# Sampled attention over cached keys: the keys turned by VectorE in 32 by 32 blocks instead of by TensorE

**Trace summary.** One profiled execution on the slowest core, in us unless ns is written; L12 is line 12 of the kernel. 1 busy time (PEld: TensorE's weight loads), 2 busy tenths in 40 slices (PEclk: granted clock), 3 DMA queues, 4 the chain that ended last, 5 costly groups with the idle time before them and its releaser, 6 DMA issues. The chain is left out here.

```text
span 3970.6 us, 65048 instructions
## 1 busy us (share of the span) xinstructions
PE 3517.1 (89%) x21092; PEld 2636.2 (66%) x21092; DVE 1636.8 (41%) x3074; ACT 1347.9 (34%) x2380; POOL 446.6 (11%) x683
## 2 busy tenths in 40 slices
PE   6999699985799999989999785999978999769998
PEld 5888588863455555555555475788856767558887
DVE  3222311323344444444454265433335676643333
ACT  3111211102233333333333243333335666632322
POOL 0000000101022222222222244000000000000000
PEclk9999899977799999999999887999989999879999
DMA  5323522445577777767776587333334343142221
GB/s 153 110 107 129 176 102 101 136 94 162 163 227 232 224 235 217 243 210 237 236 226 202 161 283 248 122 127 126 111 128 173 122 123 127 57 168 90 90 90 54
DMA packets 381103, 627.47 MB, mean 158 GB/s; under 512 B 124121, under 2 KB 182402, under 8 KB 380803
## 3 DMA queue, kind: packets, MB, share of 16 engines
q1 hardware_dynamic: 339026, 487.55, 38.2%
q0 software_dynamic: 41792, 136.48, 10.9%
HBM read 488.67 MB, written 135.22 MB: 157 GB/s over the span
## 5 line engine op out<-in xcount | busy, mean ns | idle before, releaser
L1654 PEld LDWEIGHTS att_samp_ps_t<-att_tables_ident,att_samp_k_ring 128*128 128x128 f32 x2048 | 237.7, 146 | 278.1 <-issue 227.7
L123 PE MATMUL in_ps_z<-in_w_hi,in_u_hi 128*128 128x512 f32 x952 | 374.6, 393 | 42.5 <-DVE in_w_lo L157 42.5
L1654 PE MATMUL att_samp_ps_t<-att_tables_ident,att_samp_k_ring 128*128 128x128 f32 x2048 | 338.3, 290 | 80.5 <-DVE att_samp_kt L1458 45.2
L1250 POOL DMA_DIRECT2D att_samp_v_ring<-cache_v x512 | 274.9, 537 | 976.5 <-issue 973.2
L125 PE MATMUL in_ps_z<-in_w_hi,in_u_lo 128*128 128x512 f32 x952 | 373.1, 392 | 0.0
L124 PE MATMUL in_ps_z<-in_w_lo,in_u_hi 128*128 128x512 f32 x952 | 373.0, 392 | 0.0
L1342 ACT COPY att_samp_kt<-att_samp_ps_t 128x512 f32<-128x512 f32 x256 | 149.8, 585 | 497.7 <-PE att_samp_ps_t L1654 497.0
L1458 DVE COPY att_samp_kt<-att_samp_ps_t 128x512 f32<-128x512 f32 x256 | 176.3, 688 | 291.4 <-PE att_samp_ps_t L1654 286.5
L1608 PE MATMUL att_fox_ps_o<-att_fox_prob,att_fox_v_one 128*65 128x512 f32 (+3 forms) x640 | 287.7, 533 | 3.8 <-ACT att_fox_prob L1311 3.8
L1407 DVE TENSOR_REDUCE att_fox_part_max<-att_fox_ps_n 128x1 f32<-128x512 f32 (+2 forms) x320 | 195.1, 610 | 125.6 <-PE att_fox_ps_n L1575 116.4
L123 PEld LDWEIGHTS in_ps_z<-in_w_hi,in_u_hi 128*128 128x128 f32 x952 | 180.6, 190 | 81.3 <-issue 29.0
(11 more groups left out here) (376 smaller groups left out, 7020.5 us busy)
## 6 DMA issues: line engine op xcount, KB each, us to landing
att_samp_v_ring<-cache_v POOLq DMA_DIRECT2D x512, 256.0 KB, 3.8
att_samp_k_ring<-cache_k SPq DMA_DIRECT2D x512, 256.0 KB, 3.5
tail_a_hi<-a_hi SPq DMA_DIRECT2D x34, 512.0 KB, 5.8
tail_a_lo<-a_lo SPq DMA_DIRECT2D x34, 512.0 KB, 6.1
in_w_stage<-w_in_even SPq DMA_DIRECT2D x64, 256.0 KB, 6.6
lru_u_hi<-u_hi SPq DMA_DIRECT2D x8, 2048.0 KB, 7.9
lru_u_lo<-u_lo SPq DMA_DIRECT2D x8, 2048.0 KB, 13.2
in_x<-x SPq DMA_DIRECT2D x17, 512.0 KB, 3.8
```

The lines of the kernel that those rows point to most:

```text
L123: pe.matmul(out, act_hi, w_hi, start=start, stop=False)
L1250: pool.dma_start(v_ring[:, p, g, :], row(io["cache_v"], page)).then_inc(vp_in[y], 16)
L1654: last = pe.transpose(ps_t[:, a * PAGE:(a + 1) * PAGE], k_ring[:, n % 2, p, a * P:(a + 1) * P], ident[:, :])
```

**Starting point.**

- runs: 3967.52, 3968.7, 3961.97 us; median 3967.52
- profiled execution, span: 3970.6 us; no time of its own is listed beside the span
- busy in the span: TensorE 3517.1 us (89%), VectorE 1636.8 (41%), ScalarE 1347.9 (34%), GpSimd 446.6 (11%)
- matmul and weight-load instructions: 21092 each
- granted TensorE clock, mean: 0.941
- `attention`: opening, seven steps with keys, last step: 153.7, 1113.6, 97.2 us

**Reference program.**

```python
def fox_sample(q, k, v, logf, k_past, v_past, logf_past):
    rel = lax.cumsum(lp, axis=1, reverse=True) - lp
    cn = jnp.cumsum(logf, axis=1).transpose(0, 2, 1)
    s_past = jnp.einsum('bqhd,bkhd->bhqk', q, k_past) * scale
    s_past = s_past + cn[..., None] + rel.transpose(0, 2, 1)[:, :, None, :]
    ...
    p = jax.nn.softmax(jnp.concatenate([s_past, s_new], axis=-1), axis=-1)
    o = jnp.einsum('bhqk,bkhd->bqhd', p[..., :P], v_past)
    return o + jnp.einsum('bhqk,bkhd->bqhd', p[..., P:], v)
```

**Change tried.** Keys. GpSimd gathers a whole group at once by an indirect DMA: partition 32n + i of `k_ring` gets four consecutive keys (4i to 4i+3) of page n, 8 KB in one piece, 1 MB in all. The ring holds two groups with one semaphore each. VectorE turns each half of a group (two slots, 1024 columns) in 32 x 32 blocks straight from SBUF to `kt`, so that partition 32n + d holds dimension d of page n. TensorE, ScalarE and the bank take no part. The row numbers come from small index tables that are made in sample retention and kept in `samp_rows_now`.

Scores. `samp_q_blocks` holds the queries block-diagonal over the four pages of a group. A group takes 16 matmuls of 32 x 128: 8 heads times two halves of 32 dimensions.

The rest follows from the layout. Bias rows, exponents (two of 256 columns instead of one of 512, stored in the order that the values need), the copy after `s_flip` (now on ScalarE) and the weighing (16 matmuls of 16 x 128 into one accumulator) change shape. The maximum of a query over its four quarters now goes over TensorE and back (`s_peak`, `s_peak_turn`, `s_negate`, `s_back`, `s_stat`), and the joining at the end of a step is shorter (`s_invert`, `s_rows`). New scores and flips use parts of `samp_ps_t`. The value loads move from GpSimd's queue to SP's. The "page" spacing in `merge` is gone. The core of the diff follows, in this order: the list of the samples' work, SyncE's loads, GpSimd's gathers, ScalarE's and VectorE's copies and transposes, TensorE's matmuls and waits, the host's arrays.

```diff
+                    out.append((0.5, "s_turn", n, 0))
                 if v and n == 0:
-                    out.append((0.45, "s_flip", 0))
+                    out += [(0.45, "s_flip", 0), (0.2, "s_flip_new")]
+                if k and n == 0:
+                    out.append((0.5, "s_score_new"))
                 if k:
-                    out.append((0.45, "s_turn", n, 2))
+                    out.append((0.5, "s_turn", n, 1))
                     if n:
                         out.append((1.0, "s_score", n - 1))
                 if v:
                     out.append((1.0, "s_weigh", c, y))
-                if k and n == 0:
-                    out.append((0.3, "s_score_new"))
                 if k:
-                    out.append((0.45, "s_turn", n, 3))
                     if n and y == 0:
                         out.append((0.0, "s_keep", c - 1))
...
             if v:
-                out += [(0.2, "s_weigh_new"), (0.1, "s_move")]
+                out.append((0.2, "s_weigh_new"))
             if k:
-                out += [(1.0, "s_score", NKG - 1), (0.3, "s_keep", NVC - 1)]
+                out += [(1.0, "s_score", NKG - 1), (0.6, "s_keep", NVC - 1), (0.8, "s_top", NVC - 1), (0.5, "s_peak")]
             if v:
-                out += [(0.3, "s_moved"), (0.6, "s_pick")]
+                out.append((0.0, "s_move"))
             if k:
-                out += [(0.6, "s_top", NVC - 1), (0.4, "s_negate")]
+                out += [(0.5, "s_peak_turn"), (0.3, "s_negate")]
             if v:
-                out += [(0.4, "s_share"), (0.6, "s_rows")]
+                out.append((0.3, "s_invert"))
             if k:
-                out.append((0.3, "s_exp", 1, 0))
+                out += [(0.5, "s_back"), (0.4, "s_stat"), (0.5, "s_exp", 1, 0)]
+            if v:
+                out.append((0.6, "s_rows"))
...
-            def s_turn(t, i, par, n, p):
-                b = t + 1
-                if static(b, NB - 2) and n + 2 >= NKG:
+            for y in range(2):
+                load_pages(0, 0, y)
+
+            def s_weigh(t, i, par, c, y):
+                if last_head(t) and c + 1 >= NVC:
                     return
-                sp.wait_ge(*s_turned.at(b, n * KG + p))
-                load_page(b, n + 2, p)
+                sp.wait_ge(*s_weighed.at(t, 2 * c + y))
+                sp.sem_inc(sp_passed, 1)
+                if c + 1 < NVC:
+                    load_pages(t, c + 1, y)
+                else:
+                    load_pages(t + 1, 0, y)
...
+            def gather(b, par, n):
+
+                pool.indirect_dma_start(k_ring[:, n % KR, :], None, io["cache_k"],
+                                        bass.IndirectOffsetOnAxis(ap=rows_now[:, par, n:n + 1], axis=0)).then_inc(kp_in[n % KR], 16)
 
...
+            def s_turn(t, i, par, n, p):
+                b, bpar = t + 1, 1 - par
+                if p == 0 or (static(b, NB - 2) and n + KR >= NKG):
+                    return
+                pool.wait_ge(*k_turned.at(b, n))
+                if n + KR == NKG:
+                    pool.wait_ge(*rows_kept.at(b + 1))
+                pool.sem_inc(pool_passed, 1)
+                if n + KR < NKG:
+                    gather(b, bpar, n + KR)
+                else:
+                    gather(b + 1, par, n + KR - NKG)
 
...
-            def s_turn(t, i, par, n, p):
-                if p % 2:
-                    return
-                b = t + 1
-                act.wait_ge(*s_turned.at(b, n * KG + p))
-                if p == 0:
-                    act.wait_ge(*s_scored.at(b, n - 2))
-                act.copy(kt[:, n % 2, :, p * PAGE:(p + 1) * PAGE], ps_t[:, :].rearrange("p (a k) -> p a k", a=PAIRS)).then_inc(k_even.sem, 1)
...
+            def s_flip(t, i, par, c):
+                act.wait_ge(*flipped.at(t, c))
+                act.wait_ge(*s_weighed.at(t, 2 * (c - 2) + 1))
+                act.copy(by_quarter(prob_t[:, c % 2, :]), ps_t[:, :].rearrange("p (x n q) -> p x n q", n=SLOTS, q=NS)).then_inc(flip_kept.sem, 1)
...
             def s_turn(t, i, par, n, p):
-                if p % 2 == 0:
-                    return
+
                 b = t + 1
-                dve.wait_ge(*s_turned.at(b, n * KG + p))
+                if p == 0:
+                    dve.wait_ge(kp_in[n % KR], 16 * (b * (NKG // KR) + n // KR + 1))
+                    dve.wait_ge(*s_scored.at(b, n - 2))
+                two = SLOTS // 2
+                ins = dve.transpose(kt[:, n % 2, :, :].rearrange("p c (s i) -> p s c i", s=SLOTS)[:, p * two:(p + 1) * two],
+                                    k_ring[:, n % KR, p * two * W:(p + 1) * two * W])
                 if p == 1:
-                    dve.wait_ge(*s_scored.at(b, n - 2))
-                dve.tensor_copy(kt[:, n % 2, :, p * PAGE:(p + 1) * PAGE], ps_t[:, :].rearrange("p (a k) -> p a k", a=PAIRS)).then_inc(k_odd.sem, 1)
+                    ins.then_inc(k_turned.sem, 1)
...
-            def s_flip(t, i, par, c):
-                dve.wait_ge(*flipped.at(t, c))
-                dve.wait_ge(*s_weighed.at(t, 2 * (c - 2) + 1))
-                dve.tensor_copy(prob_t[:, c % 2, 0:KG * P], ps_t[:, :]).then_inc(flip_kept.sem, 1)
...
-                pe.wait_ge(*k_even.at(b, n * (KG // 2) + 1))
-                pe.wait_ge(*k_odd.at(b, n * (KG // 2) + 1))
-                for a in range(PAIRS):
-                    last = pe.matmul(ps_s[2 * R * a:2 * R * (a + 1), :], q_bd[:, bpar, y, a, :], kt[:, y, a, :],
-                                     start=False, stop=y == 1, skip_group_check=True)
+                pe.wait_ge(*k_turned.at(b, n))
+                for g in range(2):
+                    for half in range(2):
+                        for h in range(SLOTS):
+                            at, block = g * G // 2 + y * PAGE, 2 * (SLOTS * g + h) + half
+                            last = pe.matmul(ps_s[h * QUAD:(h + 1) * QUAD, at:at + PAGE], q_blk[:, bpar, block, :], kt[:, y, block, :],
+                                             start=False, stop=y == 1 and half == 1, skip_group_check=True)
                 last.then_inc(s_scored.sem, 1)
...
             def s_flip(t, i, par, c):
 
                 pe.wait_ge(*s_exped.at(t, c))
-                pe.wait_ge(*page_bank_read(t, "s_flip", (c,)))
+                pe.wait_ge(*flip_kept.at(t, c - 1))
+                if c == 1:
+                    pe.wait_ge(*new_kept.at(t))
+                    if not last_head(t):
+                        pe.wait_ge(*new_biased.at(t + 1))
                 pe.sem_inc(pe_passed, 1)
-                for p in range(KG):
-                    last = pe.transpose(ps_t[:, p * P:(p + 1) * P], prob_s[:, c % 2, p * PAGE:(p + 1) * PAGE], ident[:, :])
+                for x in range(KG):
+                    last = pe.transpose(ps_t[:, x * P:(x + 1) * P], prob_s[:, c % 2, x * PAGE:(x + 1) * PAGE], ident[:, :])
                 last.then_inc(flipped.sem, 1)
...
-                for p in range(2 * y, 2 * y + 2):
-                    for g in range(2):
-                        for a in range(PAIRS):
-                            strip, at = slice(2 * R * a, 2 * R * (a + 1)), p * P + 2 * R * a + R * g
-                            last = pe.matmul(ps_v[strip, g, :], prob_t[:, c % 2, at:at + 2 * R], v_ring[:, p, g, a * P:(a + 1) * P],
-                                             start=c == 0 and p == 0, stop=c == NVC - 1 and p == KG - 1 and g == 1, skip_group_check=True)
+                for p in range(KG):
+                    for a in range(PAIRS):
+                        at = p * P + (a // 2 * 2 + y) * QUAD + a % 2 * 2 * NS
+                        last = pe.matmul(acc[a * QUAD:a * QUAD + 2 * NS, :],
+                                         prob_t[:, c % 2, at:at + 2 * NS],
+                                         v_ring[:, y, p, a * P:(a + 1) * P], start=c == 0 and y == 0 and p == 0, stop=False, skip_group_check=True)
                 last.then_inc(s_weighed.sem, 1)
...
             def s_flip_new(t, i, par):
-                if not last_head(t):
-                    pe.wait_ge(*new_biased.at(t + 1))
                 pe.wait_ge(*new_exped.at(t))
+                pe.wait_ge(*flip_kept.at(t, 0))
                 pe.sem_inc(pe_passed, 1)
-                pe.transpose(flip_at, prob_new[:, :], ident[:, :]).then_inc(new_flipped.sem, 1)
+                for g in range(2):
+                    last = pe.transpose(flip_at[:, g, :], prob_new[:, g, :], ident[:, :])
+                last.then_inc(new_flipped.sem, 1)
...
+            def s_peak_turn(t, i, par):
+                b, bpar = t + 1, 1 - par
+                pe.wait_ge(*s_topped.at(b))
+                pe.wait_ge(*flip_kept.at(t))
+                pe.sem_inc(pe_passed, 1)
+                pe.transpose(ps_t[0:2, 0:P], top_s[:, bpar, :], ident[:, :]).then_inc(peak_turned.sem, 1)
+
+            def s_back(t, i, par):
+                b = t + 1
+                pe.wait_ge(*neg_made.at(b))
+                pe.wait_ge(*closing.at(t, 0))
+                pe.sem_inc(pe_passed, 1)
```

(8 more changed lines are left out.)

406 lines of the change are left out of this document (213 added, 193 removed).

**After the run.** The kernel now needs 7.1% less time.

The changed kernel takes **3686.28 us** (median of four runs, 3679.39 to 3690.23), where the kernel before has 3968.11 (four runs). The ratio is 0.9295, 95% interval 0.928 to 0.9311: faster by 7%. The forecast was 3636, its range 3572 to 3775. It saved 282 us where the forecast had 332.

A forecast was written before the change was run, and what follows sets the result against it. TensorE was taken to bound the seven heads with keys. From 3970.6 us, 288 saved in those heads and 45 in the opening, plus 1 in the last head, gave 3638.6 profiled, about 3636 as median; range 3572 to 3775.

The forecast's parts named there:

- term 1: Heads with keys: TensorE loses all 256 key transposes, 40.7 us busy a head, and 6.9 of waits before them.
- Scores (0): Heads: 16 score matmuls of 128 columns per group cost the same 1.06 us as 4 of 512, so no change.
- Small work (+1.6): TensorE, per head: new keys' scores from 4 to 16 matmuls and three more single transposes add 1.6 us.
- The new wait (+1.2): TensorE, per head: s_flip_new waits for ScalarE's copy of the bank it shares with s_flip, adding 1.2 us.
- VectorE (85): VectorE, per head: loses key and flip copies, gains 32 transposes at 1.20 us; busy goes from 75.2 to 85 us.
- It fits, barely: Heads: a VectorE transpose pair of 2.4 us fits between fox reductions coming every 3.0 us, hidden beside TensorE.
- Gathers and the opening: 1 MB gathers land in 8.4 us alone, 11.6 with V traffic, not bounding heads; opening 109 us against 154, saving 45.
- GpSimd was not held up: Rival for the heads: VectorE transposes delay GpSimd's gather issue by 2.4 us; head 131, total 3744 us, chance 0.16.
- The VectorE rival: Heads: transposes take 2.29 us, VectorE busy 120 a head and the bound; head 135, total 3768 us, chance 0.11.
- The starving ring: Key gathers: the ring of two starves from landings of 17.2 us on; slower than before, total 4158 us, chance 0.05.
- the dear scores: Heads: the 16 score matmuls do not overlap, 2.4 us instead of 1.06 a group; total 3799 us, chance 0.04.
- Term 7: V loads move to SP, load unchanged; ScalarE loses 18.7 us, gains 4.7 for flips and about 2 for exponents; no bound.

The follow-up runs named there:

- half gathers: Changed kernel with new flip and new scores behind the first weighing, plus each key gather cut into two of 512 KB: 3675.74 us, ratio 0.9271.
- the later flip: Changed kernel with new flip and new scores behind the first weighing: 3679.01 us; the same with value pages released in two halves: 3678.58 us.

**Why the forecast was right, and where it was wrong.**

Direction, order and range were right; the sum was 50 us too hopeful. In the trace the stages of `attention` explain 51: 7 × (126.1 − 118.0) = 57 in the heads, less 4 for an opening that was shorter than forecast and 1.5 for the last head, which became 0.5 us shorter instead of 1 longer. The profiled execution as a whole is only 39 above the 3638.6 forecast for it, because its part outside `attention` took 2593.5 us where the kernel before had 2606.1. The change hardly touches that part; in the repeat of the changed kernel it took 2598.4, so some of this is spread between executions.

1. **The transposes (term 1): the step that failed.** "284.6/7 = 40.7 us busy" was taken off a busy time of 146.7. The first is a row of a group, whose records overlap those of its neighbours; the second is the engine's, in which overlaps count once. The engine's busy time fell by 28.5 (about 29 without the new small work), and putting as many transposes back added 27.7. The rows had it: they sum to 1366.3 over 1027.1. With 30.6 the same sum gives 146.7 − 30.6 + 1.6 = 117.7 busy against 118.2 measured. A second error ran the other way and cancelled part of the first. The forecast kept the busy share of before, 92.2%, and so left 118.0 − 107.6 = 10.4 us idle in a head; measured are 7.9, a share of 93.8%. With 117.7 busy and the same share the head would have been forecast at 117.7/0.922 + 1.2 = 128.9, longer than the 126.1 measured. With the transposes at 30.6 the forecast would thus have been 3 us too long a head; had only the idle time been right, it would have been 11 too short. That it was 8 too short is in part luck.
2. **Scores (0)**: right, 121.1 for 121.7.
3. **Small work (+1.6)**: somewhat high. By its rows the small work grew by 7.3/7 = 1.0 a head; the new scores are 3.6/7 = 0.5 where 1.1 was the forecast.
4. **The new wait (+1.2)**: 1.3 measured. It was no gain in hand: with the flip moved away the head was 0.7 shorter, and TensorE's idle time hardly fell.
5. **VectorE (85)**: 84.7, and the transpose 1.22 for 1.20. "It fits, barely" was exact: 10 us more cost 3.1 a head.
6. **Gathers and the opening**: no bound in the heads, as in the sum. In the opening the cycle was priced too long, and its end too short. The timeline of the changed kernel, GpSimd's issues and VectorE's transposes:

```profile
941.21 0.96 POOL L1293 DMA_INDIRECT att_samp_k_ring<-cache_k,att_samp_rows_now  x1 [4.18 <-ACT att_fox_k_a L1379]
941.80 2.37 DVE L1512 STREAM_TRANSPOSE att_samp_kt<-att_samp_k_ring 128x1024 f32<-128x1024 f32 x2 [0.22 <-DVE att_fox_k_b L1501]
944.98 0.96 POOL L1293 DMA_INDIRECT att_samp_k_ring<-cache_k,att_samp_rows_now  x1 [2.16 <-DVE att_samp_kt L1512]
946.79 1.25 DVE L1512 STREAM_TRANSPOSE att_samp_kt<-att_samp_k_ring 128x1024 f32<-128x1024 f32 x1 [1.52 <-DMA att_samp_k_ring<-cache_k,att_samp_rows_now]
948.61 1.23 DVE L1512 STREAM_TRANSPOSE att_samp_kt<-att_samp_k_ring 128x1024 f32<-128x1024 f32 x1
950.65 0.94 POOL L1293 DMA_INDIRECT att_samp_k_ring<-cache_k,att_samp_rows_now  x1 [4.71 <-DVE att_samp_kt L1512]
951.78 2.37 DVE L1512 STREAM_TRANSPOSE att_samp_kt<-att_samp_k_ring 128x1024 f32<-128x1024 f32 x2 [1.16 <-DMA att_samp_k_ring<-cache_k,att_samp_rows_now]
```

Two of these gathers end a wait, 946.79 − 941.21 = 5.6 us and 951.78 − 944.98 = 6.8 us after their issue, where 8.4 was the forecast. Over the whole opening VectorE waits for eleven gathers, 5.5 to 7.7 us after their issue, with a median of 5.9. A megabyte is no slower than the 512 KB transfers of the earlier trace rows, so those were no yardstick for bytes. The Trainium skill, "DMA: Bandwidth & Descriptors", section "Anatomy of one DMA — SWDGE (gpsimd) path", gives an estimate of 4.4 for it: too short here, but nearer than the forecast for most of the eleven.

That 104.7 came so near to 109 is in part luck. The first group was turned 15.7 us in (forecast 19), the sixteen groups took 76.4 (forecast 86), and from there to the first exponent of new scores it took 12.6, where the forecast had 3: the last looks and the maxima's way over TensorE and back lie there. Nor was the opening "made of waits for key gathers": VectorE waited 13.2 us for them.

7. **Rivals.** GpSimd was not held up: 932 to 1021 ns per indirect issue in the changed kernel. That alone says little, since there no issue lies inside a transpose. With half gathers 118 of 256 issues begin during one and 25 lie wholly inside; these 25 have a median of 938 ns, the others that touch no transpose 937. One of them:

```profile
946.84 1.23 DVE L1518 STREAM_TRANSPOSE att_samp_kt<-att_samp_k_ring 128x1024 f32<-128x1024 f32 x1
947.08 0.94 POOL L1298 DMA_INDIRECT att_samp_k_ring<-cache_k,att_samp_rows_now  x1 [2.65 <-DVE att_samp_kt L1518]
```

The rule in the Trainium skill, "SBUF — State Buffer", section "SBUF: two separate sides", of a two-port VectorE operation that locks GpSimd out, is not seen at work with these transposes. The VectorE rival missed at 1.22 us, but not by a wide berth: with 102.5 us of VectorE a head, the head was 133.4, close to the rival's 135 at 120. The starving ring and the dear scores did not come. In the rivals' sums the openings are some 4 and 6 us off (131 and 135 a head go with 26 and 28 saved there, not 30 and 34), which changes no rival's place.

**What to carry to other kernels.**

Take off an engine's busy time only what is counted the same way: sum all groups' rows of the stretch first, and scale by the engine's busy time over that sum, or read start to start in the timeline. Short matmuls in small batches are a bad case: here 0.159 us by the row and 0.11 to 0.12 by the other measures. And an engine that is busy two thirds of a stretch can be full already, if others wait for it through a single bank, as VectorE was here; a run with a little extra work on it tells.

**What the runs showed of the hardware that was not expected.**

- A VectorE transpose of 128 x 1024 f32 in 32 x 32 blocks takes 1.22 us, the time of a copy of that size.
- The opening's granted clock is 0.57, where it was 0.70 before, so it spends most of its time at the lower level (1.2 GHz). TensorE is busy 66% of it, as against 65%, but that is at the slower clock: it has less work. Three other executions in which the opening's work is the same or nearly so (the repeat and the two with the later flip) have 0.61. No run here tells what the opening would take at the higher one.
- ScalarE's exponents of 256 columns whose results are written four elements apart cost nearly as much as plain ones of twice the width. The first line is from the kernel before; the source, the bias and the sum that they also form are of the same kind in both:

```profile
L1358 ACT ACTIVATE att_samp_prob<-att_samp_scores,att_samp_stats 128x512 f32<-128x512 f32 x56 | 40.3, 719 | 4.7 <-DVE att_samp_stats L1489 4.7
L1406 ACT ACTIVATE att_samp_prob<-att_samp_scores,att_samp_stats 128x256 f32<-128x256 f32 x112 | 76.9, 759 | 20.3 <-DVE att_samp_stats L1559 20.3
```

By the records 759 ns for 256 columns against 719 for 512; from its start to the start of ScalarE's next instruction, 550 ns against 613 (medians). The spacing of the writes is the likely cause, but no run changes it alone. Term 7 of the forecast had about 2 us a head for the exponents in two halves; the records grew by (76.9 − 40.3)/7 = 5.2. At 49 us of ScalarE a head nothing shows of it.
